# Four kinds of core program instead of two in a split of one sequence over eight cores

**Trace summary.** The page is one execution under the profiler, slowest core; times in us unless marked ns, Lnnn a source line. Parts: engine busy times, 40 slices in busy tenths (PEclk is TensorE's granted clock), DMA queues, the critical chain, the costliest instruction groups (busy, mean ns, idle before and its releaser), DMA issues.

```text
span 435.0 us, 7072 instructions; the slowest of 8 cores (422.2 to 435.0 us)
## 1 busy us (share of the span) xinstructions
PE 420.9 (97%) x2779; PEld 382.1 (88%) x2779; DVE 335.2 (77%) x534; ACT 281.8 (65%) x438; POOL 32.2 (7%) x48
## 2 busy tenths in 40 slices
PE   5999899999999999999999999999999999999993
PEld 4888666878667799999999999999999999999992
DVE  2583878999956999886999887988878767755544
ACT  2557799979449596567766665656666456554742
POOL 0000723223000000000000000000000000010000
PEclk8899999898899888999998998989889899999998
DMA  5999899009907740044477666555656688884002
GB/s 162 270 338 323 264 331 316 5 2 261 316 12 205 190 141 0 2 140 122 126 195 203 185 194 185 168 171 172 187 186 185 173 221 252 257 228 139 2 2 87
DMA packets 20775, 75.25 MB, mean 173 GB/s; under 512 B 2304, under 2 KB 3072, under 8 KB 20736
## 3 DMA queue, kind: packets, MB, share of 16 engines
q1 hardware_dynamic: 20736, 74.73, 57.0%
HBM read 73.77 MB, written 0.95 MB: 172 GB/s over the span
## 4 chain that ended last, share of the span: by engine, by line
PE 92%; DVE 3%; issue 2%; ACT 1%; DVEq 1%
PE ps L525 75%; PE ps L634 7%; PE ps L569 6%; PE ps L650 2%; DVE xlo L1259 1%; DVE X L1167 1%; PE ps L758 1%; DVEq L1526 1%; PE ps L576 0%; PE ps L666 0%; DVE OUT L1470 0%; PE ps L579 0%; PE ps L582 0%; PE ps L556 0%; ACT R L848 0%
## 5 line engine op out<-in xcount | busy, mean ns | idle before, releaser
L525 PE MATMUL ps<-Ulo,whi 128*128 128x234 f32 (+1 forms) x416 | 119.1, 286 | 0.0
L525 PE MATMUL ps<-Uhi,whi 128*128 128x234 f32 (+1 forms) x416 | 119.0, 286 | 0.0
L525 PE MATMUL ps<-Uhi,wlo 128*128 128x234 f32 (+1 forms) x416 | 118.5, 285 | 0.0
L1110 DVE TENSOR_TENSOR wlo<-raw,whi 128x1024 fp32r<-128x1024 f32 x76 | 90.8, 1222 | 21.7 <-ACT whi L777 21.7
L777 ACT ACTIVATE whi<-raw 128x1024 fp32r<-128x1024 f32 x76 | 78.8, 1051 | 23.0 <-PE ps L525 20.2
L525 PEld LDWEIGHTS ps<-Ulo,whi 128*128 128x128 f32 x416 | 84.7, 204 | 0.0
L525 PEld LDWEIGHTS ps<-Uhi,wlo 128*128 128x128 f32 x416 | 84.7, 204 | 0.0
L525 PEld LDWEIGHTS ps<-Uhi,whi 128*128 128x128 f32 x416 | 84.5, 203 | 0.0
L525 PE MATMUL ps<-Fhi,wlo 128*128 128x232 f32 x192 | 53.7, 280 | 0.0
L525 PE MATMUL ps<-Flo,whi 128*128 128x232 f32 x192 | 53.6, 279 | 0.0
L525 PE MATMUL ps<-Fhi,whi 128*128 128x232 f32 x192 | 53.6, 279 | 0.0
(11 more groups left out here) (160 smaller groups left out, 729.4 us busy)
## 6 DMA issues: line engine op xcount, KB each, us to landing
raw<-panels SPq DMA_DIRECT2D x80, 512.0 KB, 5.2
whole<-panels SPq DMA_DIRECT2D x19, 512.0 KB, 9.7
xraw<-x_chunks SPq DMA_DIRECT2D x12, 512.0 KB, 11.1
rows_r<-x_rows SPq DMA_DIRECT2D x8, 512.0 KB, 18.8
opening<-first SPq DMA_DIRECT2D x7, 512.0 KB, 8.5
rows<-x_rows SPq DMA_DIRECT2D x6, 512.0 KB, 16.4
raw<-x_rows SPq DMA_DIRECT2D x2, 512.0 KB, 18.1
xs<-x_own SPq DMA_DIRECT2D x1, 1000.0 KB, 13.5
```

What stands on the lines that cost most here:

```text
L525: mm = pe.matmul(out, w, x, start=first and i == 0, stop=last and i == 2)
L1110: v.tensor_tensor(low(n)[:], raw[slot(n)][:], f32(high(n)[:]), ALU.subtract).then_inc(panel_lo, 1)
```

**Starting point.**

- time, median of 3 runs: 422.16 us (421.33 to 425.98)
- profiled execution, slowest core: 435.0 us
- spans of the eight cores in it: 422.2 to 435.0 us
- median of die 0 and of die 1: 430.2 us, granted clock 0.944; 429.8 us, 0.934
- busy share of the slowest core (core 2): PE 97%, VectorE 77%, ScalarE 65%, GpSimd 7%
- engines in the chain that ended last: PE 92%, DVE 3%, issue 2%, ACT 1%
- DMA of that core: 75.25 MB, mean 173 GB/s

**Task.**

```python
h = x                                              # (1, 2048, 1024)
u = rms_norm(h, g_mix)
z = u @ w_in                                       # 1024 -> 512 (lru) + 512 (gate) + 512 (pool)
xc = causal_dwconv(z_lru, w_conv_lru, b_conv_lru)  # 4 taps
r, i = sigmoid(xc @ w_a + b_a), sigmoid(xc @ w_x + b_x)      # 8 heads of 64
log_a = -8 * r * softplus(-lam); a = exp(log_a)
h_t = a_t * h_(t-1) + sqrt(1 - a_t^2) * (i_t * xc_t)         # scan over all tokens before
y_lru = h_t * gelu(z_gate)
y_pool = multiscale_pool(z_pool)                   # windows 2, 4, 8, 16, then a 128x128 matmul per group
h = h + concat(y_lru, y_pool) @ w_out              # 1024 -> 1024
up = causal_dwconv(rms_norm(h, g_ffn) @ w_up)      # 1024 -> 6144, 3 taps
h = h + (gelu(gate) * val) @ w_down                # 3072 -> 1024
h = h + sigmoid(rms_norm(h, g_ple) @ w_ple_gate + b_ple_gate) * (p @ w_ple_proj)
out = rms_norm(h, g_final)
```

**Patch.** The two kinds become four, with two cores each, one on each die. Everything that depends on the number of chunks is made to hold for a stream of two chunks. The sizes of the buffers for the own tokens are laid out for each kind by itself, where they were laid out for the largest of both. No product, conversion or vector operation has another form than before, apart from its number of columns.

| cores | own tokens | chunk x chunks = stream |
|---|---|---|
| 0, 4 | 290 | 312 x 2 = 624 |
| 2, 6 | 278 | 384 x 3 = 1152 |
| 3, 7 | 256 | 416 x 4 = 1664 |
| 1, 5 | 200 | 512 x 4 = 2048 |

```diff
--- before.py
+++ after.py
@@ -50,8 +50,8 @@
     rows: int
 
 
-SHAPES = (Shape((0, 1, 4, 5), 280, 384, 3, 3),
-          Shape((2, 3, 6, 7), 232, 512, 4, 4))
+SHAPES = (Shape((0, 4), 290, 312, 2, 3), Shape((2, 6), 278, 384, 3, 3),
+          Shape((3, 7), 256, 416, 4, 4), Shape((1, 5), 200, 512, 4, 4))
 assert sum(len(s.cores) * s.own for s in SHAPES) == SEQ
 ORDER = [core for s in SHAPES for core in s.cores]
 OWNED = {core: s.own for s in SHAPES for core in s.cores}
@@ -193,19 +193,15 @@
             return ctx.enter_context(nc.semaphore(name))
 
 
-        most = OWN_MOST + HALO
         par = shared("par", [P, NPAR])
         tiny = shared("tiny", [P, 40 + 4 * CHUNKS_MOST * 4])
         eps_t = tiny[:, 16:17]
         at += 32
         whi_at, wlo_at = room(RING * PANEL * 4), room(RING * PANEL * 4)
         opening = shared("opening", [P, DT + DT * 2 * MOST], F32, whi_at - DT * 4)
+        raw_at = room(RAW_RING * PANEL * 4)
+        warm = shared("warm", [P, MOST], F32R, raw_at + (RAW_RING - 1) * PANEL * 4)
         x0, x1 = room(2 * DT * MOST * 4), room(2 * DT * MOST * 4)
-        w0 = room(max(2 * DT * LRU * 4, 2 * FT * OWN_MOST * 4 + aligned(GROUPS * most * 4) + aligned(PLE_TILES * OWN_MOST * 4)
-                      + P * 4 + DT * most * 4 - 2 * DT * MOST * 4))
-        w_end = at
-        warm = shared("warm", [P, MOST], F32R, w0 + 2 * DT * LRU * 4)
-        assert w0 + 2 * DT * LRU * 4 + MOST * 4 <= w_end
         ps = ctx.enter_context(nc.psum_tensor("ps", [P, 8, BANK], F32))
 
         par_in, gw_in, p_in, h_in = sem("par_in"), sem("gw_in"), sem("p_in"), sem("h_in")
@@ -274,8 +270,8 @@
             def place(name, shape_, dt=F32, offset=None):
                 return shared(f"{name}{number}", shape_, dt, offset)
 
-            bias_seg = place("bias_seg", [P, GROUPS * BEGUN])
-            rstd = [place(f"rstd{i}", [P, CHUNK]) for i in range(2)]
+            w0 = at
+            at += 2 * DT * LRU * 4
 
 
 
@@ -284,8 +280,10 @@
             xlo = [place(f"xlo{i}", [P, DT, CHUNK], F32R, o + DT * CHUNK * 4) for i, o in enumerate((x0, x1))]
             wl_hi = place("wl_hi", [P, DT, LRU], F32R, w0)
             wl_lo = place("wl_lo", [P, DT, LRU], F32R, w0 + DT * LRU * 4)
-
             tile = WIN * 4
+            after_f = max(x1 + 2 * FT * OWN * 4, w0 + 4 * PANEL * 4)
+            w_end = max(w0 + 2 * DT * LRU * 4, after_f + aligned(GROUPS * tile) + aligned(PLE_TILES * OWN * 4) + P * 4 + DT * tile)
+            at = w_end
             Yhi = place("Yhi", [P, DT, WIN], F32R, x0)
             zp_at = x0 + aligned(DT * tile)
             ZPS = place("ZPS", [P, GROUPS, WINP], F32, zp_at)
@@ -293,7 +291,7 @@
             assert zp_at + GROUPS * WINP * 4 <= x0 + PIECES * PANEL * 4
             Fhi = place("Fhi", [P, FT, OWN], F32R, x1)
             Flo = place("Flo", [P, FT, OWN], F32R, x1 + FT * OWN * 4)
-            behind = max(x1 + 2 * FT * OWN * 4, w0 + 4 * PANEL * 4)
+            behind = after_f
             G = place("G", [P, GROUPS, WIN], F32, behind)
             behind += aligned(GROUPS * tile)
             p_own = place("p_own", [P, PLE_TILES, OWN], F32, behind)
@@ -304,6 +302,8 @@
             Ylo = place("Ylo", [P, DT, WIN], F32R, behind)
             assert behind + DT * tile <= w_end
 
+            bias_seg = place("bias_seg", [P, GROUPS * BEGUN])
+            rstd = [place(f"rstd{i}", [P, CHUNK]) for i in range(2)]
             gw = place("gw", [P, 2 * GROUPS, P])
 
 
@@ -341,7 +341,7 @@
             assert 12 * CHUNK * 4 <= 6 * D * 4
             OUT = place("OUT", [P, DT, OWN], F32, x1)
 
-            raw = [place(f"raw{i}", [P, PANEL]) for i in range(RAW_RING)]
+            raw = [place(f"raw{i}", [P, PANEL], F32, raw_at + i * PANEL * 4) for i in range(RAW_RING)]
             R, I, S = ([[place(f"{n}{s}{p}", [P, 2, CHUNK], F32, (whi_at, r_at)[s] + (2 * i + p) * 2 * CHUNK * 4)
                          for p in range(PAIRS)] for s in range(2)] for i, n in enumerate(("R", "I", "S")))
             whi = [place(f"whi{i}", [P, PANEL], F32R, whi_at + i * PANEL * 4) for i in range(RING)]
@@ -356,7 +356,7 @@
             out_low = [place(f"out_low{i}", [P, PANEL], F32R, x1 + i * PANEL * 4) for i in range(DT)]
             pg_hi = [place(f"pg_hi{i}", [P, PANEL], F32R, x0 + i * PANEL * 4) for i in range(PG_AHEAD)]
             pg_lo = [place(f"pg_lo{i}", [P, PANEL], F32R, x0 + (PG_AHEAD + i) * PANEL * 4) for i in range(PG_AHEAD)]
-            assert at <= nc.sbuf_usable_end, (at, nc.sbuf_usable_end)
+            assert at <= nc.sbuf_usable_end, (number, at, nc.sbuf_usable_end)
 
             state, half_decay, ndecay, pbs = (tiny[:, i * GROUPS:(i + 1) * GROUPS] for i in range(4))
             sp = tiny[:, 20:20 + 5 * GROUPS]
@@ -471,6 +471,9 @@
 
                 def whole_panel(n):
                     sync.dma_start(whole[n][:], wpan[n]).then_inc(whole_in[n], 16)
+
+                def own_columns():
+                    sync.dma_start(xs[:].rearrange("p a b -> p (a b)"), x_own[:, 0:DT * WINP]).then_inc(xs_in, 16)
 
                 for i in range(PIECES):
                     x_piece(1, i)
@@ -485,11 +488,16 @@
                     for i in range(PIECES):
                         x_piece(t, i)
                     if t == 2:
-                        sync.dma_start(xs[:].rearrange("p a b -> p (a b)"), x_own[:, 0:DT * WINP]).then_inc(xs_in, 16)
+                        own_columns()
                         whole_panel(AT["pp", 0])
                         whole_panel(AT["pool",])
+                if CHUNKS == 2:
+                    own_columns()
 
                 sync.wait_ge(pe_step, STEP["L", LAST - 1, GROUPS - 1])
+                if CHUNKS == 2:
+                    whole_panel(AT["pp", 0])
+                    whole_panel(AT["pool",])
                 for n in range(AT["pp", 0]):
                     whole_panel(n)
                 for n in range(NATIVE, NATIVE + RAW_RING):
@@ -827,7 +835,8 @@
                 def last_conv_begun(p):
 
                     act.wait_ge(z_ready, PAIRS * LAST + p + 1)
-                    act.wait_ge(gated, PAIRS * (LAST - 2) + p + 1)
+                    if LAST >= 2:
+                        act.wait_ge(gated, PAIRS * (LAST - 2) + p + 1)
                     for j in range(2):
                         m = 2 * p + j
                         for s, (begin, end) in enumerate(CUT[LAST]):
@@ -843,7 +852,7 @@
                         act.wait_ge(state_kept, PAIRS * (t - 2) + p + 1)
                     elif slot_of(t):
 
-                        act.wait_ge(row_squared, (2 + p) * ROWS if t else CHUNKS * ROWS)
+                        act.wait_ge(row_squared, CHUNKS * ROWS)
                     for j in range(2):
                         a.activation(R[slot_of(t)][p][:, j, :], ps[:, bank_of(t, j), 0:CHUNK], ACT.Sigmoid, bias=col("b_a", 2 * p + j)
                                      ).then_inc(tanh_done, 1)
@@ -889,7 +898,7 @@
                 row_roots(1)
                 act.wait_ge(sp_done, 1)
                 for t in range(1, CHUNKS):
-                    if t == 1:
+                    if t == 1 and CHUNKS > 2:
                         row_squares(2, 0, 2)
                     rstd_out(t)
                     if t + 1 < CHUNKS:
@@ -1474,14 +1483,17 @@
 
         programs = [group(number, shape) for number, shape in enumerate(SHAPES)]
 
-        assert SHAPES[0].cores == (0, 1, 4, 5) and SHAPES[1].cores == (2, 3, 6, 7)
-
-        def by_core(eng, who, which, arg):
-
-            with eng.If(who % 4 < 2):
-                programs[0][which](arg)
+        assert all(s.cores[1] == s.cores[0] + CORES // 2 for s in SHAPES)
+
+        def by_core(eng, who, which, arg, first=0, n=CORES // 2):
+
+            if n == 1:
+                programs[next(k for k, s in enumerate(SHAPES) if first in s.cores)][which](arg)
+                return
+            with eng.If(who % (CORES // 2) < first + n // 2):
+                by_core(eng, who, which, arg, first, n // 2)
             with eng.Else():
-                programs[1][which](arg)
+                by_core(eng, who, which, arg, first + n // 2, n // 2)
 
         block = ctx.enter_context(nc.Block())
 
```

**Outcome.** Slower: a run takes 2.4% more time than it did.

The changed kernel took 432.65 us (median of 5 runs, 431.01 to 437.2), the kernel before 423.12 us (median of 5): a ratio of 1.0236 with a 95% interval of 1.0168 to 1.0303. So it is slower by 1.7 to 3.0%, and by more than the 0.7% that I forecast. Cores 3 and 7 set the end, as forecast; the size was missed. In some executions one die is granted a lower clock and the kernel takes 3 to 14% longer; the medians are over all runs, while the ratios and mean spans leave such executions out (one of these five of the kernel before, 3 of its 16 later ones, and 3 of 10 in the first experiment).

What follows compares the result with a forecast made beforehand. The heaviest core sets the time, with TensorE busy without a break behind the start: cores 3 and 7, at 422.2 plus about 2.5 us (21 less for stream, 22 to 25 more for own tokens), forecast 425 us, range 419 to 430.

Steps and rivals of the forecast that it cites:

- The forecast for the work: Cores 3 and 7 against the old long-stream program: 384 fewer stream tokens, 24 more own tokens, 1.4 to 3.6 us more.
- the reason given: On cores 3 and 7, 24 added own tokens (22 to 25 us) outweigh 384 fewer stream tokens (21 us).
- 21 us less for 384 fewer stream tokens: Stream of cores 3 and 7: 384 tokens fewer than in the old long-stream program save 21 us.
- The price of 0.055 us for a token: Stream token: stage P began at 79.7 us behind 1152 tokens, 128.6 behind 2048; 48.9 us for 896.
- an own token costs 0.93 to 1.02 us: Own token on any core: 0.07 us in stages P and G, 0.86 to 0.95 us from there to the end.
- the two old kinds ended together: Kernel before, die 1: light-stream and long-stream cores ended at 429.8 and 429.7 us, so both give the prices.
- The way to the other side: Cores 3 and 7: higher clock, or 416-column chunks draining earlier at VectorE, ends at 418 us; faster by over 1%: 0.13.

Runs made afterwards that it cites:

- the first experiment: The changed kernel with its four programs reordered so that that of cores 3 and 7 comes first: 424.04 us, ratio 1.0004 to the kernel before.

**Why the prediction was wrong in its size.**

The kernel became 2.4% slower, 432.65 us against 423.12. The prediction said that cores 3 and 7 would set the end and the time would rise to 425 us, with 430 as its upper bound. The core and the direction came out; the size did not, and the forecast for two of the four kinds was far off.

**The main cause is the code, not the work.** The prediction counted tokens only, and took TensorE to be busy without a break on all cores behind the start. It put the branches that reach four programs instead of two at nothing. The program of cores 3 and 7 lies last, behind two taken branches over whole programs. There VectorE stood still for 6.5 and 5.0 us, and SyncE, which waits for VectorE and ScalarE before its third opening transfer, issued that at about 15 us and then stood 5.4 and 3.8 us itself, so that the second chunk of the stream was fetched from 30.2 us on. On core 2 of the kernel before, behind one branch, it was about 7 and 11.8 us. TensorE of core 3 was busy 18.8 of the first 30 us. With the order of the four programs changed and nothing else, so that theirs came first, it was busy 28.2 of the first 30 us:

```profile
0.00:30.00 30.00, 18.76 (x77) 16.69 (x78) 10.31 (x19) 10.27 (x18) 0.76 (x6) 0.83 0.54 154
...
0.00:30.00 30.00, 28.17 (x133) 26.33 (x134) 18.73 (x46) 19.53 (x32) 0.76 (x6) 1.00 0.93 318
```

(Core 3 as changed, then with its program first; the columns are length, busy time and number of PE, PEld, DVE, ACT and POOL, granted clock, DMA share and GB/s.) In that order core 3 reached stage P, the first stage behind the stream, at 104.1 us instead of 126.2, the mean span of cores 3 and 7 fell from 430.6 to 417.7 us, and the kernel took 424.04 us: all of the loss was gone (ratio to the kernel before 1.0004, interval 0.9981 to 1.0027). With the four programs in their order but the old two sizes of work in them, the mean span of cores 3 and 7 was 426.7 us, where the kernel before has 419.6, and the kernel took 429.86 us, 1.3% more than before. The new work then brought these cores to 430.6, by 4.0 us more. The forecast for the work was 1.4 to 3.6 us; it came close because its two steps, below, missed in opposite directions.

How a branch makes an engine stand still is argued, not shown by an experiment. The Trainium skill states a mechanism in "Runtime: NRT & Kernel Launch", section "Instruction fetch mechanics": a taken branch whose target lies outside of the small window of instructions already fetched makes the engine wait for a DMA fetch. The trace agrees with it: VectorE and SyncE stood in these gaps without a wait that the profile shows, and core 3 fetched 17 packets of instructions in the first 45 us, but 3 when its program came first.

**The core and the direction were luck in part.** With their program first and the same work, cores 3 and 7 ended at 417.7 us, before cores 1 and 5 (419.9) and cores 2 and 6 (419.4, whose program then stood last). So cores 3 and 7 set the end by their place in the code, and not by the reason given. That this kernel's 424.04 us lies beside the forecast of 425 is luck too: cores 1 and 5, which ended last there, were forecast some 30 us lower.

**The step "21 us less for 384 fewer stream tokens" failed for cores 3 and 7.** The price of 0.055 us for a token was the difference between a program that is fallen into and one behind a branch, so it held part of a jump (the second chunk was fetched from 9.38 us on core 4 and from 13.11 on core 6), and it did not hold in the last place of the code. There core 3 reached stage P at 133.9 us with the old work (a stream of 2048) and at 126.2 with the new (1664), which is 7.7 us. On their twin on the other die, core 7, it was 135.6 and 124.8 us, so 9.3 us on average. The longer stream lost less by a late fetch: fetched 13.9 us later (28.34 us on core 3 against 14.47 on core 1) it reached stage P 8.1 us later, where the shorter one, fetched 21.0 us later, reached it 22.1 us later. Why is not shown.

**The step "an own token costs 0.93 to 1.02 us" holds only above some 240 columns.** At the full granted clock a matmul of the MLP started every 0.111 us with 202, 218 or 234 columns, every 0.112 with 242, 0.119 with 258 and 0.128 with 280. So the 32 tokens taken from cores 1 and 5 gave them 2.3 us (424.1 us with 232 tokens and 421.8 with 200, from the same place in the code) and not the 30 that I forecast. Above that width the price holds: with 16 of their 256 tokens taken away, cores 3 and 7 fell by 16.0 us. The 24 tokens added to them crossed the 240 columns and cost 15.8 us in the profiled executions and not 22 to 25: 14.6 behind the last matmul of stage G (274.9 us against 260.3, from there to the end) and 1.2 in stages P and G (34.1 against 32.9). In these executions the spans are 427.95 (the old work in the last place, mean of both cores) - 9.3 + 15.8 = 434.5 us for the changed kernel; this closes by construction, as the stretches make up the span. The profiled executions set the new work at 6.5 us, where the mean spans give 4.0: the terms are good to 2 or 3 us.

What holds the interval at 0.111 us is open. The Trainium skill, in "TensorE: Matmul & The Clock Gate", section "LDWEIGHTS (loading the stationary operand)", gives a weight load the length P / 1.2 ns for P columns, which makes an estimate of 107 ns for the 128 here. The measured 0.111 us between starts lies close to it. The profile's own records of a weight load are longer, 192 ns each on core 1, and overlap. That the weight load holds the interval fits, but no run changed the weights to show it.

**The step "the two old kinds ended together" came from one execution** in which TensorE was granted 0.926 to 0.961. In 13 runs at 0.98 to 0.99 the cores with the long stream took 419.8 us and the others 415.2. So cores 3 and 7 started from the heavier side.

**The way to the other side** that I named, a higher clock by lighter cores, did not come about: with the old work in four programs the clock was as high as with the new. Whether 416-column chunks drain earlier at VectorE was not measured by itself.

What the change won is seen on cores 0, 4, 2 and 6 (398.8 and 411.3 us), none of which set the end. With 16 own tokens given from cores 3 and 7 (240 left) to cores 1 and 5 (216) the kernel took 426.26 us: cores 3 and 7 fell to 414.6 us, cores 1 and 5 rose by only 1.4 to 423.2 and set the end.

What was not tried: SyncE's wait for the other engines' arrival was left where it is, so how the 22 us at the end of the stream divide between that wait, the jumps of SyncE and those of the other engines is read from the trace alone.

**What to carry to other kernels.**

A program for each kind of core is not free: price each taken branch over a whole program at the start of every engine that takes it, and what waits for it, and give the first place in the code to the core that sets the end. Before tokens are moved between cores, look at the interval between starts of matmuls at two widths. Where it does not fall, the tokens that are taken away give next to nothing and those that are added cost next to nothing (here below some 240 columns: 16 more for 1.4 us). And take prices and balances from cores or runs with the same granted clock.

**What was not expected of the hardware.**

- Behind each of two taken branches over whole programs VectorE and SyncE of cores 3 and 7 stood for 3.8 to 6.5 us. On core 3 the last place in the code instead of the first cost 22.1 us at the end of its stream: the loads, and all that is made from them, start behind the branches.
- The place in the code sets when the second chunk is fetched, whatever the work: 8.9 to 9.5 us in the first place, 13.2 to 14.5 in the second, 17.7 to 21.8 in the third and 28.3 to 31.8 in the last, in the four kernels with four programs.
- The end costs as well: from SyncE's last issue to the end of the span it was 5.6 us for a program in the first place and 2.4 us for the same program in the last, and over all cores of the four kernels 5.6 to 6.3 us in the first place, 5.0 to 6.1 in the second, 2.8 to 4.0 in the third and 2.3 to 2.8 in the last. That this is the jump out of the branches is read from the order alone.
- f32r matmuls with a new weight tile each started every 0.111 us at 202 and at 234 columns alike, at a granted clock of 1.00.
